# Forget logits and HGRN queries first in each step, and the output norm and residual sum in one VectorE instruction

**Profile.** One profiled execution on the slowest core, in us unless ns is written; L12 is line 12 of the kernel. 1 busy time (PEld: TensorE's weight loads), 2 busy tenths in 40 slices (PEclk: granted clock), 3 DMA queues, 4 the chain that ended last, 5 costly groups with the idle time before them and its releaser, 6 DMA issues.

```text
span 2621.1 us, 66409 instructions; the slowest of 8 cores (2597.0 to 2621.1 us)
## 1 busy us (share of the span) xinstructions
PE 2273.4 (87%) x19856; PEld 1359.3 (52%) x19856; DVE 1686.8 (64%) x4424; ACT 1372.2 (52%) x2804; POOL 1340.5 (51%) x1704
## 2 busy tenths in 40 slices
PE   2578989899899999989778999999899999899985
PEld 1235555555555555555545555555555555555553
DVE  1256667667666766766647667667666766766764
ACT  0335555555555555555435555555555555555553
POOL 1135565555555555555544554555555455455554
PEclk8889999999999999999989999999999999999997
DMA  9774655554454444333585333333343333333322
GB/s 162 122 119 97 110 89 109 101 102 98 95 109 83 100 91 91 77 84 89 122 197 157 84 66 87 82 75 76 84 88 65 85 84 64 89 80 75 78 76 66
DMA packets 409725, 249.40 MB, mean 95 GB/s; under 512 B 370080, under 2 KB 371232, under 8 KB 408736
## 3 DMA queue, kind: packets, MB, share of 16 engines
q1 hardware_dynamic: 394656, 193.23, 34.0%
q0 software_dynamic: 14720, 51.91, 10.4%
HBM read 158.03 MB, written 50.86 MB: 80 GB/s over the span
## 4 chain that ended last, share of the span: by engine, by line
DVE 22%; POOL 22%; PE 19%; issue 16%; ACT 11%; DMA 7%; DVEq 1%; another core or an unknown queue 1%; POOLq 1%; ACTq 1%; SPq 0%
PE R L262 12%; POOL Gb L783 6%; POOL xr L786 5%; ACT Gb L514 5%; DVE O L600 4%; POOL Tst L853 4%; DVE Gb L649 3%; PE R L254 3%; DVE ssh L635 3%; ACT PTr L507 2%; DVE kt L657 2%; DMA qaT<-xn 2%; POOL msy L774 2%; DMA OaT<-O 2%; POOL rsh L848 2%
## 5 line engine op out<-in xcount | busy, mean ns | idle before, releaser
L254 PE MATMUL R<-Win,xT 128*128 128x512 bf16 (+1 forms) x4608 | 1008.9, 372 | 62.2 <-DMA xT<-xn 39.9
L254 PEld LDWEIGHTS R<-Win,xT 128*128 128x128 bf16 x4608 | 434.5, 99 | 533.6 <-issue 112.6
L262 PE MATMUL R<-xT,Win 128*128 128x128 bf16 x8192 | 536.2, 230 | 189.5 <-DVE Gb L620 145.8
L262 PEld LDWEIGHTS R<-xT,Win 128*128 128x128 bf16 x8192 | 504.8, 103 | 214.4 <-issue 208.3
L760 POOL TENSOR_TENSOR qt<-qs,Qb 128x256 bf16<-128x256 f32 x128 | 87.4, 683 | 527.3 <-ACT Qb L525 527.3
L613 DVE TENSOR_TENSOR PTr<-PTr,prv 128x512 bf16<-128x512 bf16 x240 | 145.9, 646 | 309.5 <-ACT PTr L501 309.0
L649 DVE TENSOR_TENSOR_SCAN Gb<-scm,Gb 128x520 f32<-128x520 bf16 x128 | 159.0, 1242 | 190.8 <-ACT Gb L514 190.8
L344 PE MATMUL R<-Wout,OhT 128*128 128x512 bf16 x1024 | 256.4, 385 | 11.4 <-DMA OhT<-O 11.4
L344 PE MATMUL R<-Wout,OaT 128*128 128x512 bf16 x1024 | 242.6, 380 | 3.6 <-DVE Wout L555 3.6
L514 ACT ACTIVATE Gb<-Xb,fa,fb 128x128 f32<-128x128 f32 x512 | 210.2, 485 | 60.0 <-POOL Gb L788 59.8
L450 ACT ACTIVATE Xb<-xt 128x1024 f32<-128x1024 f32 x64 | 67.7, 1057 | 287.9 <-DVE kt L658 268.5
(11 more groups left out here) (97 smaller groups left out, 3887.7 us busy)
## 6 DMA issues: line engine op xcount, KB each, us to landing
xt<-x SPq DMA_DIRECT2D x64, 512.0 KB, 3.7
xr<-x SPq DMA_DIRECT2D x64, 512.0 KB, 4.7
x<-xr SPq DMA_DIRECT2D x32, 512.0 KB, 3.1
out<-xr SPq DMA_DIRECT2D x32, 512.0 KB, 3.1
w<-w_in POOLq DMA_DIRECT2D x16, 800.0 KB, 9.0
Win<-w_in POOLq DMA_DIRECT2D x6, 2048.0 KB, 64.2
Win<-w POOLq DMA_DIRECT2D x6, 2048.0 KB, 20.2
Wout<-w_out POOLq DMA_DIRECT2D x1, 4096.0 KB, 33.0
```

The source lines that it names most:

```text
L254: mm = e.matmul(P_[:, 0:n], lhsT=xT[:, c, :], rhs=Win[:, c, c0:c0 + n], start=(c == 0), stop=(c == 7))
L262: mm = e.matmul(P_[:, a * 128:(a + 1) * 128], lhsT=Win[:, c, c0 + a * 128:c0 + (a + 1) * 128], rhs=xT[:, c, :], start=(c == 0), stop=(c == 7))
```

**Old kernel.**

- median of 3 runs: 2681.67 us (2630.59 to 2756.36)
- profiled execution, own time: 2622.6 us
- its span: 2621.1 us
- spans of the 8 cores: 2597.0 to 2621.1 us
- granted TensorE clock of the cores: 0.954 to 0.961
- PE busy: 2273.4 us (87%)
- DVE, ACT, POOL busy: 1686.8, 1372.2, 1340.5 us

**Computes.**

```python
def hybrid_layer(x, w_in, w_out, g_pre, g_post, lb, g_head, sinks):
    h = rms_norm(x, g_pre)
    proj = jnp.einsum('bsd,de->bse', h, w_in)                    # 1024 -> 6400
    q_h, f_h, i_h, z_h, q_a, k_a, v_a, z_a = jnp.split(proj, SPLIT_POINTS, axis=-1)
    o_h = hgrn2(q_h, f_h, i_h, lb)        # 8 heads, 128x128 state, chunks of 64
    o_h = rms_norm(o_h, g_head).reshape(B, S, HG_WIDTH).astype(z_h.dtype) * jax.nn.silu(z_h)
    ...
    q_a = rotary(q_a.reshape(B, S, ATT_HEADS, ATT_HEAD_DIM), pos)        # 16 heads of 64
    k_a = rotary(k_a.reshape(B, S, ATT_KV_HEADS, ATT_HEAD_DIM), pos)     # 2 heads of 64
    o_a = sliding_window_attention(q_a, k_a, v_a, sinks).astype(z_a.dtype) * jax.nn.silu(z_a)
    y = jnp.einsum('bse,ed->bsd', jnp.concatenate([o_h, o_a], axis=-1), w_out)
    return x + rms_norm(y, g_post)
```

**Modification.** TensorE: the order of the first seven groups is f, f, q, q, qa, qa, kv instead of qa, qa, kv, f, f, q, q, and the work for tile m moves with it. Norm and residual sum of the output, two GpSimd instructions, become one of VectorE, placed after the norm of the next input. VectorE's rotary products come after attention gating and score masks of tile m, in turn with its state sums and sums of squares. GpSimd takes the roots of the norms first, and copies the decay `xe` out of Xb. The squares of x go to PTr instead of Xb, and come after tanh and SiLU. The transpose of the next input is issued ahead of the store of the output, and that of the queries ahead of that of the keys. The order of the weight loads follows the groups.

```diff
-        tk = qs[:].rearrange("p a t -> p (a t)")[:, 0:256].rearrange("p (i c) -> p i c", i=4)
+        tk = PTr[:, 0, 0:256].rearrange("p (i c) -> p i c", i=4)
...
+                    e.wait_ge(e_qa, 2 * (g + 1))
+                    e.dma_start_transpose(out=qaT[:], in_=qa[:]).then_inc(d_qaT, 16)
                     e.wait_ge(e_kdup, g + 1)
                     e.wait_ge(e_qkc, 4 * g)
                     e.dma_start_transpose(out=kT[g % 2][:], in_=kdup[:].rearrange("p a u c -> p (a u c)")).then_inc(d_kT, 16)
-                    e.wait_ge(e_qa, 2 * (g + 1))
-                    e.dma_start_transpose(out=qaT[:], in_=qa[:]).then_inc(d_qaT, 16)
...
-                if m >= 1:
-                    x_dst = x1 if (m - 1) < NT and NL > 1 else out
-                    e.wait_ge(e_yadd, m)
-                    e.dma_start(out=x_dst[rows(m - 1), :], in_=xr[:]).then_inc(d_st, 16)
                 if g + 1 < N:
                     e.wait_ge(p_zh, 2 * (g + 1))
                     e.wait_ge(e_xn, g + 2)
                     e.dma_start_transpose(out=xT[:], in_=xn[:]).then_inc(d_xT, 16)
                     load_cs(g + 1)
+                if m >= 1:
+                    x_dst = x1 if (m - 1) < NT and NL > 1 else out
+                    e.wait_ge(e_yadd, m)
+                    e.dma_start(out=x_dst[rows(m - 1), :], in_=xr[:]).then_inc(d_st, 16)
+                if g + 2 < N:
+                    load_x(g + 2)
...
                 l = g // NT
                 new = g % NT == 0 and g < N
-
-                if new and m >= 0:
+                if g < N:
+                    e.wait_ge(d_xT, 16 * (g + 1))
+                    if new:
+                        e.wait_ge(d_w[l]["f"], 16)
+                    channels_out(g, 0, CF, p_f)
+                if m >= 0:
                     qk_cur(m, 1)
+                if g < N:
+                    channels_out(g, 1, CF + 512, p_f)
+                    if new:
+                        e.wait_ge(d_w[l]["q"], 16)
+                    channels_out(g, 2, CQ, p_q)
+                    channels_out(g, 3, CQ + 512, p_q)
+                if m >= 0:
                     pv(m, 1)
+                if g < N:
+                    if new:
+                        e.wait_ge(d_w[l]["qa"], 16)
+                    tokens_out(g, 4, CQA, 512, p_qa)
+                if m >= 0:
                     scores(m, 0)
                     scores(m, 1)
                 if g < N:
-                    e.wait_ge(d_xT, 16 * (g + 1))
-                    if new:
-                        e.wait_ge(d_w[l]["qa"], 16)
-                    tokens_out(g, 0, CQA, 512, p_qa)
-                if m >= 0 and not new:
-                    qk_cur(m, 1)
-                if g < N:
-                    tokens_out(g, 1, CQA + 512, 512, p_qa)
+                    tokens_out(g, 5, CQA + 512, 512, p_qa)
                     if new:
                         e.wait_ge(d_w[l]["kv"], 16)
-                    tokens_out(g, 2, CKV, 256, p_kv)
-                    if new:
-                        e.wait_ge(d_w[l]["f"], 16)
-                    channels_out(g, 3, CF, p_f)
-                if m >= 0 and not new:
-                    pv(m, 1)
-                if g < N:
-                    channels_out(g, 4, CF + 512, p_f)
-                if m >= 0 and not new:
-                    scores(m, 0)
-                    scores(m, 1)
-                if g < N:
-                    if new:
-                        e.wait_ge(d_w[l]["q"], 16)
-                    channels_out(g, 5, CQ, p_q)
-                    channels_out(g, 6, CQ + 512, p_q)
+                    tokens_out(g, 6, CKV, 256, p_kv)
                 if m >= 0:
                     hgrn_out(m, 0)
...
             def x_squares(g):
                 e.wait_ge(d_x, 16 * (g + 1))
                 if g:
-                    e.wait_ge(e_kt, 2 * (g - 1))
-                    e.wait_ge(e_Sp, np_(g - 1))
+                    e.wait_ge(e_pv, 4 * (g - 1))
                     e.wait_ge(e_xms, g)
-                e.activation(out=Xf[:, 0:1024], in_=xt[:], func=AF.Square, accum_out=ssx[:]).then_inc(e_xsq, 1)
+                e.activation(out=PTr[:, 1, :], in_=xt[:], func=AF.Square, accum_out=ssx[:]).then_inc(e_xsq, 1)
 
...
-                    if g + 1 < N:
-                        x_squares(g + 1)
                     for h in range(2):
                         e.wait_ge(p_f, 2 * g + h + 1)
-                        e.wait_ge(e_kt, 2 * g)
-                        e.wait_ge(e_Sp, np_(g))
-                        e.wait_ge(e_xsq, min(g + 2, N))
-                        e.activation(out=th[:, h4(h), :], in_=R[(15 * g + 3 + h) % 4][:].rearrange("p (a t) -> p a t", a=4), func=AF.Tanh, scale=0.5).then_inc(c_th, 1)
-                if g < N:
+                        if m >= 0:
+                            e.wait_ge(e_kt, 2 * m + h + 1)
+                            e.wait_ge(e_xe, m + 1)
+                        e.activation(out=th[:, h4(h), :], in_=R[(15 * g + h) % 4][:].rearrange("p (a t) -> p a t", a=4), func=AF.Tanh, scale=0.5).then_inc(c_th, 1)
                     for h in range(2):
                         e.wait_ge(p_q, 2 * g + h + 1)
                         e.wait_ge(e_qt, 2 * g)
-                        e.wait_ge(e_kr, g + 1)
-                        e.activation(out=qs[:, h4(h), :], in_=R[(15 * g + 5 + h) % 4][:].rearrange("p (a t) -> p a t", a=4), func=AF.Silu).then_inc(c_qs, 1)
+                        e.activation(out=qs[:, h4(h), :], in_=R[(15 * g + 2 + h) % 4][:].rearrange("p (a t) -> p a t", a=4), func=AF.Silu).then_inc(c_qs, 1)
+                if g + 1 < N:
+                    x_squares(g + 1)
...
+            def y_sum(m):
+                e.wait_ge(e_yrs, m + 1)
+                e.wait_ge(c_yt, 2 * (m + 1))
+                e.wait_ge(d_xr, 16 * (m + 1))
+                e.scalar_tensor_tensor(out=xr[:], in0=yt, scalar=rsy[:], in1=xr[:], op0=ALU.mult, op1=ALU.add).then_inc(e_yadd, 1)
...
-                if g < N:
-                    e.wait_ge(d_cs, 16 * (g + 1))
...
-                        rot_products(R[(15 * g + h) % 4][:], dst, 8).then_inc(c_rot, 1)
...
-                    e.tensor_copy(out=Vaug[g % 2][:, :, 0:64], in_=KV[:, 128:256].rearrange("p (g c) -> p g c", g=2)).then_inc(c_VA, 1)
                 if m >= 0:
                     gate_attention(m, 1)
                     for h in range(2):
...
                         e.wait_ge(e_Sp, np_(m) + 1)
                         e.wait_ge(e_O, 2 * m)
                         e.tensor_copy(out=S_bf[:].rearrange("p a v -> p (a v)"), in_=Tst[:]).then_inc(e_Sbf, 1)
-                if m >= 0:
-                    state(m, 0)
-                    sum_squares(m, 0)
-                    state(m, 1)
-                    sum_squares(m, 1)
+                if g < N:
+                    e.wait_ge(d_cs, 16 * (g + 1))
+                for h in range(2):
+                    if g < N:
...
+                        if h == 1:
+                            e.wait_ge(e_xsq, min(g + 2, N))
+                        rot_products(R[(15 * g + 4 + h) % 4][:], dst, 8).then_inc(c_rot, 1)
+                    if m >= 0:
+                        state(m, h)
+                        sum_squares(m, h)
+                if g < N:
+                    KV = R[(15 * g + 6) % 4]
+                    e.wait_ge(p_kv, g + 1)
+                    e.wait_ge(e_qa, 2 * g + 1)
+                    rot_products(KV[:, 0:128], [tk[:, i, :].rearrange("p (a c) -> p a c", a=2) for i in range(4)], 2).then_inc(c_krot, 1)
+                    if g < 2:
+                        e.wait_ge(i_ones, 2)
+                    if m >= 0:
+                        e.wait_ge(e_pv, 4 * g)
+                    e.tensor_copy(out=Vaug[g % 2][:, :, 0:64], in_=KV[:, 128:256].rearrange("p (g c) -> p g c", g=2)).then_inc(c_VA, 1)
                 if m >= 0:
                     gate_hgrn(m, 0)
                     gate_hgrn(m, 1)
                 if g + 1 < N:
                     normed(g + 1)
+                if m >= 1:
+                    y_sum(m - 1)
...
-            def y_root_and_sum(m):
+            def y_root(m):
                 e.wait_ge(e_ysq, 2 * (m + 1))
                 e.wait_ge(e_yms, m)
                 e.tensor_tensor(out=msy[:], in0=ssy[:, 0:1], in1=ssy[:, 1:2], op=ALU.add).then_inc(e_ysum, 1)
...
                 e.wait_ge(e_yms, m + 1)
                 e.wait_ge(e_yadd, m)
                 e.tensor_tensor(out=rsy[:], in0=msy[:], in1=nhalf[:, 0:1], op=ALU.pow).then_inc(e_yrs, 1)
-                e.wait_ge(e_yrs, m + 1)
-                e.wait_ge(c_yt, 2 * (m + 1))
-                e.tensor_scalar_mul(out=yt, in0=yt, scalar1=rsy[:]).then_inc(e_ymul, 1)
-                e.wait_ge(e_ymul, m + 1)
-                e.wait_ge(d_xr, 16 * (m + 1))
-                e.tensor_tensor(out=xr[:], in0=yt, in1=xr[:], op=ALU.add).then_inc(e_yadd, 1)
+
+            def sums_zeros(m):
+
                 e.wait_ge(e_yadd, m + 1)
                 e.memset(Gb[:, :, :, 0:1], 0.0).then_inc(e_z, 1)
...
```

(130 more changed lines are left out.)

1 line of the change is left out of this document (removed).

**Forecast.** TensorE, stopped nearly every step by VectorE's late output product, bounds the kernel. About 130 us plus 10 off the median 2,681.67 and profiled 2,622.6 us give 2,541 and 2,482; predicted 2,520 us, range 2,450 to 2,610.

**Effect.** Run time went down by 5.6%.

The changed kernel took 0.944 of the time before (95% interval 0.937 to 0.951), 5.6% less. Its profiled execution took 2479.4 us where that of before took 2622.6 us. The medians of four runs each, 2575.0 us (2479.43 to 2720.18) after and 2656.5 us before, contain executions in which one die ran at a lower clock, so the ratio and the profiled executions, which contain none, are what is compared.

A forecast was written before the change was run, and what follows sets the result against it.

The forecast's parts named there:

- The limit: TensorE sets the pace; its fourth group waits for VectorE's second output-projection half, 145.8 us over 61 waits, 2.4 a step.
- The term for the sum's engine: Norm and sum leave GpSimd for one VectorE instruction of 1.56 us in idle time; ScalarE's logs start about 1.1 us earlier.
- The term of 2.1 us a step: TensorE's fourth-group wait: logs 1.1 us earlier, buffer wanted 1.0 us later; 2.1 of 2.4 us go, about 130 us.
- The small term: Projection input, no longer queued behind the store, may give 10 us more.
- The rival: VectorE stops TensorE mid-step by over 2.1 us; at 3 us a step about 2,740 us; slower by over 2%: chance 0.06.

**Why the prediction was right in its total and wrong in its terms.**

**The limit was named rightly.** The prediction said that TensorE stops once a step, at its fourth group of matmuls, until VectorE has taken the second half of the output projection out of PSUM. That wait fell from 145.8 to 44.8 us. Delaying that VectorE product by two key instructions of 0.41 us in the changed kernel raised the wait from 44.8 to 89.5 us and the profiled time from 2479.4 to 2512.4 us. The forecast for the profiled execution was 2,482 us and 2,479.4 was measured; the forecast median was 2,520 us, and the measured 2,575.0 lies in the range of 2,450 to 2,610 us. That the first pair agrees within 3 us is luck: the errors below cancel.

**Main cause.** TensorE's wait at the fourth group fell because two things came together: the forget and query groups lead, so the fourth group wants its buffer later, and the output norm no longer holds up the logs. The new order with GpSimd's norm late took 0.990 of the time before, the sum moved to VectorE alone 0.976, and the new order with the roots at the head of GpSimd's step 0.945, with or without the VectorE instruction (0.944 with it). The separate savings, 1.0% and 2.4%, make 3.4%; together they give 5.6%. In the second layer, a step took 38.5 us before, 37.5 with the new order and the norm late, 37.3 with the sum alone and 34.7 with both: 1.0 and 1.2 us less taken singly, 3.8 together. What each part of the new order is worth (the groups, VectorE's new order, the place of the squares, the order of the transposes) was not measured, nor were early roots in the old order.

**The term for the sum's engine was put on the wrong cause.** The prediction credited 1.1 us a step to moving norm and sum to VectorE, by way of earlier logs and a shorter wait. Alone in the old kernel the size is about right (2.4%, 64 us of 2,622.6, or 1.0 us a step), but the wait fell by 0.3 us only, from 2.4 to 2.1 us, and VectorE stood 63.9 us before the new instruction for the roots, which GpSimd there still takes late. In the changed kernel it is worth nothing that can be measured: with both instructions back on GpSimd the ratio was 0.945 against 0.944, since the roots now come first and ScalarE's logs hardly wait for GpSimd's zeros either way (4.2 and 0.7 us in the whole run, 59.8 before). The instruction itself took 1.28 us, not the 1.56 us of the row that was used: that row, VectorE's input norm, was itself stretched and also takes 1.28 us now. It hid in idle time as forecast.

**The term of 2.1 us a step was too large for the wait and left out the rest.** The wait fell by 101.0 us in all, where 61 times 2.1 are 128. What it left out was a gain in the second layer, where a step gained 3.8 us, and a loss in the first, where it gained 0.9 us.

- Second layer, missed gain. The same 26 steps took 1002.3 us before and 902.6 after. TensorE's idle time in them fell by 56.7 us: 37.1 of it is the wait for the output product (64.6 to 27.5 us, 1.4 us a step), and 10.6 the wait for a rotary product, which is gone. Its busy time fell by 43.0 us: 20.0 of it, 0.8 us a step, are the matmuls of the forget and query groups, one of which runs behind the wait (mean of one matmul 230 to 219 ns, granted clock 0.97 to 1.00). In the old kernel the 32 matmuls behind the wait took 2.36 to 3.56 us in 33 of 61 steps and 1.95 in the others; now they always take 1.95. The prediction had no term for the clock. The other 23 us of busy time lie mostly in the attention products; why was not found out.
- First layer, missed loss: GpSimd's transfers that cast the next layer's weights (800 or 512 KB, one a step) are now issued just ahead of the transpose of the HGRN output. Its landing took 8.3 us where it took 3.4, and one wait took the place of the other. Between 190 and 1090 us TensorE waited 6.3 us for the output product where it had waited 52.8, and 70.0 us for this transpose where it had waited 0.2. Over 23 steps there nothing was gained (879.0 us before, 882.8 after). With the transfers issued at the head of the step they took 804.7 us and the kernel 2404.5 us, 0.914 of the time before. The prediction named neither the transfers nor their place: they used to be issued ahead of the roots of the head norms, and the reordering of GpSimd's step left them behind these. What the layer did gain came behind these steps: the next ten took 377.9 us where they had taken 412.4.

**The small term failed.** The prediction gave 10 us to the transpose of the input no longer queued behind the store. TensorE's waits for it beyond the first step were 4.9 us in 12 steps (39.9 us less the longest, 35.0) and are gone, but the longest, at the start of the run, is now 43.0 us.

**The rival did not come.** It said that VectorE, with rotary products between state sums, would miss a PSUM buffer in the middle of each step. TensorE shows no wait for a rotary product after the change (27.3 us of such waits before).

**What to carry to other kernels.**

Price a wait of TensorE by what its matmuls do behind it as well: here, with waits of 2.4 us on average, the 32 matmuls behind took up to 1.6 us longer in about half of the steps (33 of 61), and with waits of about 1 us in none. When instructions are reordered on one engine, look at the transfers that engine issues too: here they took some 8 us to land, and what matters is which small transfer comes next and who waits for it. Two changes that shorten one wait need not add up: here they gave more together than apart, so run each alone before crediting one of them.

**What the runs showed of the hardware.**

- **Clock.** Behind VectorE's output product 32 matmuls took 2.36 to 3.56 us in 33 of the old kernel's 61 waits (these were of 1.98 to 2.85 us) and 1.95 us in the others; the same wait of 2.58 us was followed by 3.49 us in one step and by 1.95 in another. Behind waits of 1.07 us in the changed kernel, and of 1.74 us in the one with two key instructions ahead of the product, they took 1.95 us. After the change the second layer was granted 1.00 throughout the stretch from 1400 to 2400 us. The Trainium skill, page TensorE: Matmul & The Clock Gate, section HAM oscillation — how this bites in real kernels, describes repeated waits that let the clock fall, so that each next batch of matmuls starts slow. The trace agrees in about half of the steps; its waits are shorter than those of that section's kernel.
- **VectorE beside GpSimd.** Two-input VectorE instructions were held by long GpSimd ones: the keys' first instruction took 407 ns free and 1059 ns beside the state product; the masks of the previous tile 421 ns with the sum on VectorE, 567 with it on GpSimd, 694 with it on GpSimd and late; the input norm 1.28, 1.61 and 2.08 us in the same three kernels. That is why VectorE did more and was busy for 66 us less: the masks fell from 145.9 to 96.0 us, the keys' first instruction from 137.3 to 52.1 and the input norm from 100.0 to 82.2, against 81.8 us of the new instruction.
- **Transposes beside a bulk transfer.** The transpose of the HGRN output, issued just after an 800 KB cast transfer, landed in 8.3 us; it took 3.1 with the cast issued at the head of the step, and 3.1 in the second layer, which has none.
